# Two neighbouring rows of w1 and w3 to each partition, in pieces of 8 KB

### Which function is being tuned?

```python
xt = x.reshape(T, D)                        # 256 x 2048
combine = grouped_top2_combine(xt, w_router, b_router).astype(x.dtype)
moe = jnp.zeros_like(xt)
for e in range(N_EXPERTS):                  # w1, w3: 2048 x 1024, w2: 1024 x 2048
    he = jax.nn.silu(xt @ w1[i, e]) * (xt @ w3[i, e])
    moe = moe + combine[:, e:e + 1] * (he @ w2[i, e])
```

### What was edited?

In a piece of w1 or w3, partition p took rows p and 128 + p of the 256; now it takes rows 2p and 2p + 1, which are 8 KB without a break in HBM. To match, the gather puts the even channels of each 256 into one block of XG and the odd ones into the next, by reading every second column of X.

```diff
--- before.py
+++ after.py
@@ -374,7 +374,7 @@
                 m, q, e = c // (2 * W1C), c // 2 % W1C, c % 2
                 expert = bass.ds(pair * 2 + e, 1)
                 if m < 2:
-                    return (w1, w3)[m][0][expert, 2 * P * q:2 * P * (q + 1), :].rearrange("e (k p) n -> p (e k) n", p=P), FF
+                    return (w1, w3)[m][0][expert, 2 * P * q:2 * P * (q + 1), :].rearrange("e (p k) n -> p e (k n)", k=2), D
                 return w2[0][expert, P * q:P * (q + 1), :].rearrange("e (k p) n -> p (e k) n", p=P), D
 
             for n in range(PG_AHEAD):
@@ -951,7 +951,7 @@
                 o = PS[:, 0:4, :].rearrange("q a (k s) -> q (a k) s", s=2 * SLOTS)
                 for k in range(KT):
                     for t in range(TT):
-                        mm = pe.matmul(o[:, k, :], X[:, t, P * k:P * k + P], OH[:, t, :, :].rearrange("q e s -> q (e s)"),
+                        mm = pe.matmul(o[:, k, :], X[:, t, 2 * P * (k // 2) + k % 2:2 * P * (k // 2 + 1):2], OH[:, t, :, :].rearrange("q e s -> q (e s)"),
                                        start=(k % 4 == 0 and t == 0), stop=(t == TT - 1), skip_group_check=True)
                     if k % 8 == 7:
                         mm.then_inc(gathered, 1)
```

### What does the profiler show before the change?

The page is one execution under the profiler, slowest core; times in us unless marked ns, Lnnn a source line. Parts: engine busy times, 40 slices in busy tenths (PEclk is TensorE's granted clock), DMA queues, the critical chain, the costliest instruction groups (busy, mean ns, idle before and its releaser), DMA issues.

```text
span 1749.9 us, 22481 instructions
## 1 busy us (share of the span) xinstructions
PE 1581.6 (90%) x8954; PEld 994.0 (57%) x8954; DVE 566.5 (32%) x982; ACT 438.7 (25%) x785; POOL 86.2 (5%) x83
## 2 busy tenths in 40 slices
PE   7999999999999988999997988978879979879885
PEld 7999899999899866665423323324224324233241
DVE  4555566655566675333110001001101100110014
ACT  4444455555555453332100000000000000000001
POOL 1100033222000010000000000000000000000001
PEclk9999999999999998999999999999999999999997
DMA  8755644544655542988999999999999999999993
GB/s 303 258 189 173 193 149 141 191 145 145 228 198 185 192 144 70 366 337 339 418 409 415 415 410 418 412 409 420 410 410 420 410 414 417 410 416 414 410 419 133
DMA packets 156697, 540.54 MB, mean 309 GB/s; under 512 B 11296, under 2 KB 14048, under 8 KB 139488
## 3 DMA queue, kind: packets, MB, share of 16 engines
q1 hardware_dynamic: 155056, 533.36, 79.5%
q0 software_dynamic: 1152, 4.24, 0.7%
q10 hardware_dynamic: 432, 2.16, 0.3%
HBM read 537.58 MB, written 2.15 MB: 308 GB/s over the span
## 4 chain that ended last, share of the span: by engine, by line
PE 61%; DMA 23%; SPq 10%; DVE 3%; issue 2%; ACT 1%; POOL 0%; DVEq 0%; ACTq 0%
PE PS L727 24%; DMA ring<-in_w 15%; PE PS L740 12%; PE PS L992 10%; SPq L396 10%; DMA XL_too<-in_w 7%; PE PS L979 6%; PE PS L954 4%; PE PS L800 1%; PE PS L821 1%; PE PS L811 1%; PE PS L766 1%; PE PS L1002 1%; PE PS L749 0%; PE PS L888 0%
## 5 line engine op out<-in xcount | busy, mean ns | idle before, releaser
L1083 DVE TENSOR_TENSOR WL<-ring,WH 128x512 fp32r<-128x512 f32 x416 | 289.9, 704 | 265.8 <-ACT WH L472 262.1
L472 ACT CAST WH<-ring 128x512 fp32r<-128x512 f32 x416 | 255.4, 620 | 309.0 <-PE PS L727 168.0
L727 PE MATMUL PS<-XH,WH 128*128 128x256 f32 x1152 | 330.7, 287 | 1.6 <-DVE S L1108 1.6
L727 PE MATMUL PS<-XL,WH 128*128 128x256 f32 x1152 | 327.1, 284 | 0.0
L727 PE MATMUL PS<-XH,WL 128*128 128x256 f32 x1152 | 326.8, 284 | 0.0
L979 PE MATMUL PS<-ring,gates 128*64 128x512 f32 x976 | 229.9, 597 | 42.1 <-DMA ring<-in_w 42.1
L727 PEld LDWEIGHTS PS<-XH,WH 128*128 128x128 f32 x1152 | 222.0, 193 | 7.4 <-issue 4.7
L727 PEld LDWEIGHTS PS<-XL,WH 128*128 128x128 f32 x1152 | 222.2, 193 | 0.0
L727 PEld LDWEIGHTS PS<-XH,WL 128*128 128x128 f32 x1152 | 222.2, 193 | 0.0
L979 PEld LDWEIGHTS PS<-ring,gates 128*64 128x64 f32 x976 | 76.5, 136 | 182.6 <-issue 182.5
L992 PE MATMUL PS<-ring,gates 128*64 128x512 f32 x640 | 149.5, 612 | 11.0 <-DVE gates L1396 8.4
(11 more groups left out here) (194 smaller groups left out, 1348.2 us busy)
## 6 DMA issues: line engine op xcount, KB each, us to landing
ring<-in_w SPq DMA_DIRECT2D x202, 1024.0 KB, 18.6
ring<-in_w_in SPq DMA_DIRECT2D x66, 1024.0 KB, 5.2
XH_too<-in_w SPq DMA_DIRECT2D x58, 1024.0 KB, 18.7
XL_too<-in_w SPq DMA_DIRECT2D x58, 1024.0 KB, 18.5
QKT<-in_w SPq DMA_DIRECT2D x33, 1024.0 KB, 18.2
VB<-in_w SPq DMA_DIRECT2D x33, 1024.0 KB, 18.9
ring<-in_w_o SPq DMA_DIRECT2D x12, 1024.0 KB, 5.0
ring<-in_w_ple_gate SPq DMA_DIRECT2D x12, 1024.0 KB, 5.0
```

Of the source, the lines that this page charges most:

```text
L472: act.copy(WH[:, n % UBUF, :], slot(k)[:, UNIT * q:UNIT * q + UNIT]).then_inc(wh_ready, 1)
L727: mm = pe.matmul(o[:, m, :], a, b, start=(first and q == 0 and m % 2 == 0 and i == 0), stop=(last and q == 3 and i == 2), skip_group_check ...
L1083: dve.tensor_tensor(WL[:, n % UBUF, :], slot(k)[:, UNIT * q:UNIT * q + UNIT], WH[:, n % UBUF, :].bitcast(F32), ALU.subtract).then_inc(wl_r ...
```

### What were the times without the change?

| | |
|---|---|
| measured time, median of 3 | 1749.88 us |
| the profiled execution's own time | 1752.07 us |
| its span in the trace | 1749.9 us |
| TensorE (PE) busy | 1581.6 us, 90% |
| VectorE busy | 566.5 us, 32% |
| ScalarE busy | 438.7 us, 25% |
| moved by DMA | 540.54 MB, mean 309 GB/s |
| packets in all, and under 8 KB | 156697, 139488 |

### Faster or slower?

Change in run time: -0.8%.

The kernel after takes 1736.02 us, the median of 5 runs (1733.38 to 1740.01), beside 1749.88 us before (5 runs too, 1749.03 to 1751.75). The ratio is 0.992 with a 95% interval of 0.9904 to 0.9936: faster by 0.8%, some 14 us. The profiled execution took 1734.88 us, with a span of 1732.7 us (1749.9 before).

What follows compares the result with a forecast made beforehand. The prediction took the sixteen DMA engines to bound the loop over the expert pairs. From 1749.9 us it took 16 us for faster w1 and w3 and added 1 us for the gather: 1735 us, range 1729 to 1746.

Steps and rivals of the forecast that it cites:

- What bounds the kernel: Loop over the expert pairs: the sixteen DMA engines bound it, busy share 1.01 to 1.03, while TensorE has pauses.
- The new rate: Loads of w1 and w3 in the loop: given w2's form, they move at about 422 GB/s in place of 410.
- The size: w1 and w3 of one pair, 33.55 MB: 81.8 us falls to 79.5, gaining 2.3 us; seven pairs give 16 us.
- The count of seven: Loop over the expert pairs: seven pairs gain 2.3 us each, 16 us together.
- the first pair: First expert pair: gains nothing, since TensorE is busy all of the time there, at 363 GB/s.
- The gather: Weight loads reading every second column of X: only the first and last of nine gathers lengthen the path, 1 us allowed.
- The seven between: Gathers between first and last: filled or filling slots lie ahead of TensorE, so DMA engines go on, path not lengthened.
- The strongest way to the other side: Gather three times as long, 22 us: 44 us lost against 16 gained, 1778 us; chance of slower by over 0.2%, 0.06.

### Why was the prediction right?

The forecast was 1735 us, in a range of 1729 to 1746; 1736.02 us were measured. The main cause is the cost of each DMA packet. In the loop over the expert pairs the sixteen DMA engines are busy without a pause, and each packet (one row without a break) takes 9 ns beside the time for its bytes; rows of 8 KB in place of 4 KB halve the packets of w1 and w3, and their rate rises from 410 to 422 GB/s. With the rows left in the new neighbourhood but cut into runs of 4 KB (the second begun 256 bytes early so that the two do not join), the rate was 410 GB/s again and the kernel took 1752.1 us, against 1751.1 us for the kernel before beside it.

- **What bounds the kernel.** The prediction read that the DMA engines set the pace in the loop, from their busy share of 1.01 to 1.03 beside pauses of TensorE. Right, even in the stretches where TensorE is busy all of the time: w2 in runs of 4 KB, which comes just there, made the stretch from the first gather to the last piece of w3 7.95 us longer.
- **The new rate.** It took the rate of w2 in the same trace, 422 GB/s, for that of w1 and w3 in the same form. Measured: 422. The two levels in one trace did not show that the form was what made w2 faster, and not the matrix or the place of its loads in the pair; the prediction assumed it. It holds: with w2 in runs of 4 KB, w2 moved at 410 GB/s and w1 and w3 stayed at some 423.
- **The size.** 2.3 us in each of seven pairs, 16 us, was forecast; the stretch from the first gather to the last piece of w3 went from 994.83 to 978.01 us, 16.8 us, with a cost of 0.2 us in the first gather already taken off. That is 2.4 us a pair. The medians of the whole kernel differ by 13.9 us, where 15 were forecast with the gather's cost; their interval, 11.2 to 16.8 us, holds both. The count of seven was right. In the first pair TensorE is busy throughout and nothing was gained: its down projection began at 836.25 us before and at 835.78 after, 153.79 and 153.95 us behind the start of the first gather.
- **The gather.** 1 us was allowed. Reading every second column costs 0.40 us in 7.34 us (the first gather: 10.10 in place of 9.94 us; over all kernels run, 10.02 to 10.34 us with every second column, 9.81 and 9.94 without). On the path are 0.16 us in the first gather, by these two traces, and 0.40 in the last, so that 1 us was somewhat too much. The seven between cost nothing: with the new loads and the old gather the same stretch takes 978.27 us, with the new gather 978.01. The strongest way to the other side, a gather three times as long, was far off: it is 1.05 times as long.
- **What the prediction did not see.** It said nothing of why long rows are faster. Before, SyncE's instruction that issues a load took 2,154 ns in the median, and 333 after, so that more loads are outstanding; this could have been the reason. It is not: with the loads of w3 held back until pieces landed 13.1 us after their issue (18.7 us before, 24.5 in the same stretch after), the rate stayed at 423 GB/s and the kernel took 1735.2 us. Nor were rows handed out too slowly: with w1 and w3 in runs of 2 KB, SyncE issued 189 rows a microsecond, where the kernel before needed 100.

Four sizes of packet give the cost. In runs of 2 KB w1 and w3 move at 387 GB/s (84.7 ns a packet and engine), in runs of 4 KB at 410 (159.8 ns), in runs of 8 KB at 422 (310.6 ns). The slope between the last two is 150.8 ns for 4096 B, 27.2 GB/s an engine or 435 GB/s for sixteen, and 9 ns remain for each packet. The durations of single packets in the traces say the same: most often 84, 159 and 309 ns for 2, 4 and 8 KB, which is 75 ns for each 2 KB and 9 ns beside it, and 9 ns for a packet of 4 bytes. From the last two sizes alone 388 GB/s and 1785 us had been worked out for the kernel with 2 KB; 387 and 1784.3 us (one run) were measured.

The Trainium skill, "DMA: Bandwidth & Descriptors", section "Where 436 GB/s comes from", puts the ceiling of the sixteen ports at 435.2 GB/s; the slope of this case agrees with it. The Trainium skill, "DMA: Bandwidth & Descriptors", section "Why small descriptors are slow (HBM only)", tells of some three cycles of overhead for each packet, beside 32 bytes of metadata for each operation. The form agrees with these traces, the size does not: three cycles at the 850 MHz of that page of the Trainium skill and 32 bytes at 27.2 GB/s would be an estimate of 3.5 + 1.2 = 4.7 ns, and 9.0 to 9.6 ns were measured. The Trainium skill, "DMA: Bandwidth & Descriptors", section "Specifications", names 512 B as the least transfer for line rate; here 4 KB move 2.8% below 8 KB (410 to 422 GB/s), and the measurement decides.

The Trainium skill, "SBUF — State Buffer", says in its note on the 16-byte lines of SBUF, in the section "Door 1: The DMA port swizzle (why `[64,N]` ≈ `[32,N]`)", that float32 can be read with a stride of up to four elements for free. The trace comes near to it with a stride of two: a weight load takes 196 ns in place of 192, and the gather 5% more.

### What carries over to other kernels?

Where the DMA engines never pause, ask what a packet costs and how long the rows are: here rows of 4 KB lost 2.8% against 8 KB, and 2 KB lost 8.3%. The order of the contracted dimension is free as long as both operands of a matmul have the same, so a partition can take neighbouring rows of the weights if the small operand, here the gathered tokens, is brought into the same order; a stride of two elements in the operand that is loaded as weights costs little.
When two levels of a rate stand in one trace, the faster one is a good forecast for the transfer that is given its form; count the time only where the DMA engines set the pace. That the form makes the difference is an assumption until a run shows it, as the one with w2 in runs of 4 KB does here.

### What was not expected?

- The cost of a packet is the same from 2 to 8 KB as closely as the rates can tell (9.6 ns between 2 and 4 KB, 9.0 between 4 and 8), packets of 4 bytes take 9 ns, and the place of the rows in HBM made no difference: 994.83 us with rows 512 KB apart, 994.61 with neighbours.
- The issue of a load stalls by rows and not by bytes, and it seems by the rows that are outstanding. The median of the instruction, over the 168 loads of the loop that the trace names ring, those of w2 (128 rows each) among them, is 2,154 ns where w1 and w3 come in 256 rows a piece, 2,380 with 512 rows and 333 with 128 rows, and the pieces land 18.7, 14.4 and 23.5 us after their issue. At some 2.5 us a piece (2.7 with 512 rows) this is an estimate of 7.5, 5.3 and 9.4 pieces outstanding. Where w2 alone came in 256 rows a piece, the first two such loads of one pair were still issued in 384 ns each, and the next ones took some 4.2 us each. An instruction of SyncE that stands long on an issue is therefore no sign that the DMA engines starve: in the kernel before their share was 1.03 all the while.
